# A decoder trunk with four mixers: gate banks released on their copy, another order of the convolution's transfers, and another order of the scan on VectorE and GpSimd

### What does this kernel compute?

```python
def causal_conv(u, buf, w, b):                       # M_CONV = 4
    up = jnp.concatenate([buf, u], axis=1)
    y = b
    for j in range(M_CONV):
        y = y + up[:, j:j + T] * w[j]
    return jax.nn.silu(y), up[:, T:]

def ssd_chunk(h, x, dt, a, Bm, Cm):                  # 128 prompt tokens, or the 4 of a sample
    cum = jnp.cumsum(a, axis=1)
    seg = jnp.exp(jnp.where(mask[None, :, :, None], cum[:, :, None, :] - cum[:, None, :, :], MASK_VALUE))
    CB = jnp.einsum('bnhs,bmhs->bnmh', Cm, Bm)
    intra = jnp.einsum('bnmh,bmhp->bnhp', CB * seg * dt[:, None, :, :], x)
    cross = jnp.einsum('bnhs,bhps->bnhp', Cm, h) * jnp.exp(cum)[..., None]
    w = jnp.exp(cum[:, -1:] - cum) * dt
    h_new = jnp.exp(cum[:, -1])[:, :, None, None] * h + jnp.einsum('bmhp,bmhs->bhps', x * w[..., None], Bm)
    return h_new, intra + cross

def mamba2_mixer(z, xbc, dt_raw, A_log, dt_bias, D_skip, conv_w, conv_b, norm_g, h0, conv_buf):
    xbc, new_buf = causal_conv(xbc, conv_buf, conv_w, conv_b)
    x, Bm, Cm = jnp.split(xbc, [M_INNER, M_INNER + M_GROUPS * M_STATE], axis=-1)
    ...
    h, y = chunked_scan(ssd_chunk, h0, (x, dt, a, Bm, Cm), pick_chunk(T, M_CHUNK))
    y = y + D_skip[:, None] * x
    y = y.reshape(B, T, M_INNER) * jax.nn.silu(z)
    y = rmsnorm(y.reshape(B, T, M_GROUPS, M_INNER // M_GROUPS)).reshape(B, T, M_INNER) * norm_g
    return y, h, new_buf

def trunk_layer(x, pos, lp, states, past):
    h = rmsnorm(x, lp['norm1'])
    (..., gates) = jnp.split(h @ lp['w_in'], SPLIT_POINTS, axis=-1)
    ...                                              # o_a, o_b, o_c, o_d: attention, retention, HGRN2, Mamba-2
    up = jnp.einsum('btnw,nwd->btnd', branches, lp['w_branch'])
    g = jax.nn.sigmoid(gates.reshape(B, T, N_BRANCH, D_MODEL))
    merged = jnp.sum(g * up, axis=2)
    x = x + merged @ lp['w_out']
    ff_gate, ff_up = jnp.split(rmsnorm(x, lp['norm2']) @ lp['w_gu'], 2, axis=-1)
    return x + (jax.nn.silu(ff_gate) * ff_up) @ lp['w_down'], ...
```

### Which lines change?

A gate's last row now releases its bank with its copy, and the sigmoid signals a semaphore of its own, `gate_ready`, for which GpSimd waits before it uses the gate. In retention, weights are asked for one tile later. In the convolution, the residual `xT` is read back behind the convolution's own inputs, and TensorE enters with 2 of 10 instead of 4 of 12 shares of its products done. In the scan, the update of the running state `hp` moves behind the sum of squares, the segment factors of the next tile behind the finished rows; in the last tile the decays of the sample states are summed and exponentiated before the states are turned, GpSimd decays the first half of the states once four of eight are turned, and the spread of B (`Bx`) moves behind the sum of squares.

```diff
@@ product rows @@
+        def gates_by(k):
+            gate = "gate" + table[k][0][2:]
+            return 1 + [name for name, _, _ in jobs if name[:4] == "gate"].index(gate)
@@ take_act, a gate's row @@
                 ins = act.activation(dst[:, at // P, t], bank[:, 0:HALF], ACT.Copy)
                 if at == 3 * P and half == 1:
-                    ach.link(act, ins)
-                    ins = act.activation(dst, dst, ACT.Sigmoid)
                     ins.then_inc(S("taken_act"), 1)
+                    act.wait_ge(S("taken_act"), taken_by(k)[1])
+                    act.activation(dst, dst, ACT.Sigmoid).then_inc(S("gate_ready"), 1)
                     act.preload_act_table_set(LN_EXP)
                     return
@@ merge @@
             pool.wait_ge(S("taken_act"), taken_by(k)[1])
+            pool.wait_ge(S("gate_ready"), gates_by(k))
@@ retention, sync @@
-                        if i >= 2:
-                            stream(sp, min(job0 + i - 1, job0 + 2), l)
+                        if i >= 3:
+                            stream(sp, job0 + i - 2, l)
@@ convolution @@
-            share_c = Share("wb20", [4] + [1] * 8)
+            share_c = Share("wb20", [2] + [1] * 8)
@@ convolution, sync @@
-                    sp.dma_start(xT[:, 0:4, :], saved_x[:, 0:4, :]).then_inc(S("x_left_back"), 16)
                     sp.dma_start(cst_in[0:24, :], inp["state_conv"][lay].rearrange("o b j n -> (o b j) n")).then_inc(S("conv_in"), 16)
                     sp.dma_start(xs_in, spill_x[:, SEQ:T].rearrange("(c p) t -> p c t", p=P)).then_inc(S("d_in"), 16)
                     sp.wait_ge(S("d_padded"), 1)
                     for half in range(2):
                         sp.dma_start(raw[:, half * 4:half * 4 + 4, 3:SEQ + 3],
                                      spill_x[half * 512:half * 512 + 512, 0:SEQ].rearrange("(c p) t -> p c t", p=P)).then_inc(S("d_in"), 16)
+                    sp.dma_start(xT[:, 0:4, :], saved_x[:, 0:4, :]).then_inc(S("x_left_back"), 16)
@@ scan, gpsimd @@
-                    pool.wait_ge(S("hs_turned"), 8)
                     for half in range(2):
+                        pool.wait_ge(S("hs_turned"), 4 * half + 4)
                         for q in range(4):
                             st = h0[:, half * 4:half * 4 + 4, q, :]
                             pool.tensor_tensor(st, st, bc(dec[:, q, half * 4:half * 4 + 4], 2, P), ALU.mult).then_inc(S("ssm_decayed"), 1)
@@ scan, tensor, last tile @@
+                            pe.wait_ge(S("a_spread"), 1)
+                            for qq in range(4):
+                                mm = pe.matmul(ps[0][:, 384 + qq * NB:384 + qq * NB + NB], y[0:NS, qq * P:qq * P + P], K("seqhot")[0:NS])
                             mm.then_inc(S("d_rows"), 1)
                             pe.wait_ge(S("ssm_in"), 64)
...
-                            pe.wait_ge(S("a_spread"), 1)
-                            for qq in range(4):
-                                mm = pe.matmul(ps[1][:, qq * NB:qq * NB + NB], y[0:NS, qq * P:qq * P + P], K("seqhot")[0:NS])
-                            mm.then_inc(S("ssm_decay_sums"), 1)
@@ scan, scalar, last tile @@
                             act.activation(qt, ps[0][:, 0:258], ACT.Copy).then_inc(S("d_rows_taken"), 1)
+                            act.activation(dec.rearrange("p q b -> p (q b)"), ps[0][:, 384:416], ACT.Exp).then_inc(S("ssm_decays"), 1)
                             for b in range(NB):
...
-                            act.wait_ge(S("ssm_decay_sums"), 1)
-                            act.activation(dec.rearrange("p q b -> p (q b)"), ps[1][:, 0:32], ACT.Exp).then_inc(S("ssm_decays"), 1)
@@ scan, vector @@
                             dve.wait_ge(S("d_rows_taken"), 1)
                             dve.tensor_tensor(xw_qt.rearrange("p (x d) -> p x d", x=2), qt[:, 0:P].rearrange("p (x d) -> p x d", x=2), bc(qt[:, 2 * P:2 * P + 2], 2, 64), ALU.mult)
-                            dve.wait_ge(S("ssm_decays"), 1)
-                            dve.wait_ge(S("hs_used"), 8)
-                            dve.tensor_tensor(Bx, bc(qt[:, P:2 * P], 1, NB), bc(K("hsel"), 2, P), ALU.mult).then_inc(S("b_spread"), 1)
                         else:
-                            if i == 0:
-                                L(dve, dve.tensor_copy(hp[:, :], ps[4][:, :]))
-                            else:
-                                L(dve, dve.tensor_tensor(v3(hp, P, 8), v3(hp, P, 8), bc(ec[:, 2, :], 2, 64), ALU.mult))
-                                L(dve, dve.tensor_tensor(hp[:, :], hp[:, :], ps[4][:, :], ALU.add))
+                            dve.wait_ge(S("d_out"), i + 1)
                         dve.wait_ge(S(f"z_in{i % 2}"), 16 * (i // 2 + 1))
                         L(dve, dve.tensor_tensor(v3(t, m, 8), v3(xn, m, 8), bc(dskip[0:m, :], 2, 64), ALU.mult))
                         L(dve, dve.tensor_tensor(t[0:m, :], t[0:m, :], ps[5][0:m, :], ALU.add))
+                        if last:
+                            dve.wait_ge(S("hs_used"), 8)
                         if i > 0:
...
                         dve.tensor_reduce(ss[0:m, :], v3(t, m, 2), AX, ALU.add).then_inc(S("d_sq"), 1)
-                        if not last:
-                            segments(i + 1)
+                        if last:
+                            dve.tensor_tensor(Bx, bc(qt[:, P:2 * P], 1, NB), bc(K("hsel"), 2, P), ALU.mult).then_inc(S("b_spread"), 1)
+                        elif i == 0:
+                            L(dve, dve.tensor_copy(hp[:, :], ps[4][:, :]))
+                        else:
+                            L(dve, dve.tensor_tensor(v3(hp, P, 8), v3(hp, P, 8), bc(ec[:, 2, :], 2, 64), ALU.mult))
+                            L(dve, dve.tensor_tensor(hp[:, :], hp[:, :], ps[4][:, :], ALU.add))
                         share.point("dve", dve)
                         share.point("dve", dve)
                         dve.wait_ge(S("d_rstd"), i + 1)
                         L(dve, dve.tensor_tensor(v3(y, m, 2), v3(y, m, 2), bc(ss[0:m, :], 2, 256), ALU.mult))
                         dve.tensor_tensor(y[0:m, :], y[0:m, :], gssm[0:m, :], ALU.mult).then_inc(S("d_y"), 1)
+                        if not last:
+                            segments(i + 1)
                         dve.wait_ge(S("d_y_turned"), i + 1)
```

More of the change, by code:

```diff
@@ L128 @@
 LN_EXP = "natural_log_exp_and_others"
-LAYER_SEMS = ("proj_ready", "taken_act", "gated", "weights_in0", "weights_in1", "dve_step", "act_step",
+LAYER_SEMS = ("proj_ready", "taken_act", "gated", "gate_ready", "weights_in0", "weights_in1", "dve_step", "act_step",
               "merged", "spilled0", "spilled1", "spilled2", "spilled3", "h_ready", "next_tile_in", "ret_stored", "hgrn_stored", "ssm_stored", "x_saved", "x_back", "x_left_back", "q_in",
@@ L2423, in _ @@
                         share.point("dve", dve)
-                        dve.wait_ge(S("d_out"), i + 1)
                         if last:
                             msk = K("qmask").rearrange("p (b t) -> p b t", b=NB)
+                            dve.wait_ge(S("d_out"), 5)
                             dve.tensor_copy(v3(y, NS, 8), bc(a[0:NS, 4, :], 2, 64)).then_inc(S("a_spread"), 1)
```

### Where does the old version spend its time?

The page is one execution under the profiler, slowest core; times in us unless marked ns, Lnnn a source line. Parts: engine busy times, 40 slices in busy tenths (PEclk is TensorE's granted clock), DMA queues, the critical chain, the costliest instruction groups (busy, mean ns, idle before and its releaser), DMA issues. The chain is left out here.

```text
span 3542.1 us, 45039 instructions
## 1 busy us (share of the span) xinstructions
PE 3277.5 (93%) x17822; PEld 2297.7 (65%) x17822; DVE 1760.9 (50%) x3079; ACT 778.3 (22%) x1700; POOL 677.3 (19%) x680
## 2 busy tenths in 40 slices
PE   4999899998998889999979988999999888999998
PEld 2644555577676768888846435455766676788886
DVE  2056488134535447665412573960345434566753
ACT  1123323122323221000001223231233232110000
POOL 0010221201221143342000003112012212333400
PEclk9999999999999999999989999999999999999999
DMA  4222255533223133222232214547231330322221
GB/s 131 75 99 76 72 193 193 195 108 130 87 72 116 40 99 96 72 89 73 65 103 78 85 67 142 179 138 268 75 123 64 102 97 14 128 89 72 89 69 70
DMA packets 272577, 366.05 MB, mean 103 GB/s; under 512 B 36862, under 2 KB 168830, under 8 KB 272228
## 3 DMA queue, kind: packets, MB, share of 16 engines
q1 hardware_dynamic: 231196, 260.81, 22.5%
q0 software_dynamic: 21504, 75.51, 6.4%
q10 hardware_dynamic: 19656, 26.75, 2.1%
HBM read 312.72 MB, written 50.31 MB: 102 GB/s over the span
## 5 line engine op out<-in xcount | busy, mean ns | idle before, releaser
L439 PE MATMUL ps<-hT,ring 128*128 128x272 f32 x3072 | 778.1, 405 | 39.2 <-ACT xT L487 19.4
L439 PEld LDWEIGHTS ps<-hT,ring 128*128 128x128 f32 x3072 | 579.0, 195 | 196.2 <-issue 48.7
L433 PE MATMUL ps<-ring,hT 128*128 128x512 f32 (+2 forms) x1440 | 613.2, 569 | 41.2 <-DVE hT L691 21.1
L433 PEld LDWEIGHTS ps<-ring,hT 128*128 128x128 f32 (+1 forms) x1440 | 248.2, 190 | 305.4 <-issue 272.9
L439 PE MATMUL ps<-branchT,ring 128*128 128x272 f32 x1024 | 261.9, 411 | 23.9 <-ACT arena L490 12.1
L2608 PE MATMUL ps<-hT,ring 128*128 128x272 f32 x1136 | 275.7, 392 | 0.0
L439 PEld LDWEIGHTS ps<-branchT,ring 128*128 128x128 f32 x1024 | 199.0, 199 | 80.9 <-ACT arena L490 13.8
L2608 PEld LDWEIGHTS ps<-hT,ring 128*128 128x128 f32 x1136 | 215.8, 190 | 44.5
L2608 PE MATMUL ps<-arena,ring 128*128 128x272 f32 x720 | 172.7, 393 | 7.0 <-SPq L214 7.0
L2608 PEld LDWEIGHTS ps<-arena,ring 128*128 128x128 f32 x720 | 136.6, 190 | 35.8 <-issue 7.8
L1020 DVE MAX8 branchT<-arena 32x8 f32<-32x2080 f32 x64 | 148.2, 2316 | 2.2
(11 more groups left out here) (489 smaller groups left out, 4728.7 us busy)
## 6 DMA issues: line engine op xcount, KB each, us to landing
ring<-in_w_in SPq DMA_DIRECT2D x44, 2048.0 KB, 7.8
ring<-in_w_gu SPq DMA_DIRECT2D x44, 1024.0 KB, 6.7
spill<-stage ACTq DMA_DIRECT2D x72, 256.0 KB
arena<-spill SPq DMA_DIRECT2D x16, 1024.0 KB, 5.7
ring<-in_w_branch SPq DMA_DIRECT2D x16, 1024.0 KB, 5.0
ring<-in_w_down SPq DMA_DIRECT2D x8, 1536.0 KB, 6.5
ring<-in_w_down SPq DMA_DIRECT2D x8, 1280.0 KB, 5.7
ring<-in_w_out SPq DMA_DIRECT2D x4, 2048.0 KB, 10.3
```

The costliest lines, as they stand in the source:

```text
L433: mm = pe.matmul(bank[0:m, 0:w], hT[:, c, t0:t0 + m], slot3(j)[:, c, 0:w], start=(c == 0), stop=(c == kn - 1))
L439: mm = pe.matmul(bank[:, 0:HALF], slot3(j)[:, c, at:at + P], src, start=(c == 0), stop=(c == kn - 1))
```

### How fast was the old version?

| | |
|---|---|
| Median of 3 runs | 3549.74 us (3544.90 to 3549.85) |
| The profiled execution: own time, span | 3543.99 us, 3542.1 us |
| PE busy | 3277.5 us, 93% of the span |
| DVE busy | 1760.9 us, 50% |
| ACT busy | 778.3 us, 22% |
| POOL busy | 677.3 us, 19% |
| DMA | 366.05 MB, mean 103 GB/s |

### What did the forecast say?

The prediction took TensorE, busy for 93% of the span, to set the time, so only its waits could be regained: 6 + 4.5 + 8 + 1, about 19 us, counted as 16 off 3549.7, giving 3534 us, range 3521 to 3546.

### Did it help?

Change in run time: -1.1%.

The kernel after takes 3510.22 us (median of 4 runs, 3501.53 to 3512.32), against 3549.32 us for the kernel before: ratio 0.9887, 95% interval 0.9875 to 0.9900, 1.1% faster.

A forecast was written before the change was run, and what follows sets the result against it.

The forecast's parts named there:

- the gate's bank: Scan: TensorE, freed from the table load and 2.02 us sigmoid, gets back 3 us per layer, 6 us in all.
- the finished rows of the tiles before the last: Scan, tiles 0 to 3: finished rows come about 1.2 us earlier; two tiles per layer waited, 4 to 5 us.
- the last tile: Scan: spread of B and two row operations leave the stretch behind the states; 4 us per layer, 8 in all.
- Outside the scan nothing was counted: Where two banks alternate, freeing the gate's bank mostly moves the wait to the next bank, as ScalarE takes nothing during the sigmoid.
- The scan's new order: Scan: earlier finished rows in tiles 0 to 3, 4.5 us, and a shorter last tile, 8 us.
- 3 of 19 us off: Whole kernel: the terms sum to about 19 us; since waits shift into each other, 16 us are counted.
- Retention and the convolution: Retention's later weights counted as nothing; convolution, TensorE entering with fewer products done, 0 to 4 us, counted as 1.
- The feared wait for weights in retention: Retention: weights streamed one tile later leave TensorE waiting some 12 us per layer, giving 3558 us; chance of slower 0.07.
- the wait behind ScalarE's copy: Convolution: TensorE enters earlier, then meets the same copy queued behind the first convolution on ScalarE; 0 to 4 us gained.

### Why was the prediction wrong?

**The main cause.** The change makes the scan 15.4 us shorter in each layer, 30.9 us in all; the two profiled executions differ by 32.4 us, the medians by 39.1 us. In each scan 9.7 us of that are shorter waits of TensorE (idle 20.5 to 10.7 us), and 5.7 us are matmuls that run faster: the same 793 traced matmuls took 154.7 us before and 149.0 us after, with the granted clock at 0.94 and 0.99 of 2.4 GHz. Before, TensorE stood for 5.1, 3.2 and 6.5 us in three places of a scan. Right behind these waits the granted clock was 0.50, 0.50 and 0.51 for 5.5, 5.6 and 3.6 us: 1.2 GHz. With these waits filled with 26 useless matmuls per layer, so that no wait ended sooner, the clock there was 1.00, the scan's own matmuls took 148.8 us in the first layer, and the kernel took 3537.8 us instead of 3548.1 (ratio 0.9973, 0.9962 to 0.9983). That shows the clock as a cost of its own beside the waits.

**The step that failed: the sum priced a wait at its length.** The prediction counted 3 us per layer at the gate's bank, 2.25 us at the finished rows of the tiles before the last, and 4 us in the last tile, 9.25 us of idle time per layer. The traces show 9.7 us. The waits were thus sized rightly in sum, and the half clock behind them, 5.7 us per layer or 11 us in all, was missing: it stood in no term. The row for it was in the trace of the kernel before: four records of a product took 2.18 us right behind the wait for the sigmoid, against 1.18 us when the wait was filled.

**The single terms were less right than their sum**, so that the sum of the waits came out is in part luck. Freeing the gate's bank was counted as 6 us of waits, all in the scan. Alone it took 5 us off the kernel (ratio 0.9986, 0.9976 to 0.9995), but idle time in a scan fell by 1.1 us only, from 20.5 to 19.4: TensorE ran on and waited for ScalarE's next copies, behind the same sigmoid. Outside the scan nothing was counted, because the wait would mostly move to the next bank; in HGRN2 it went, and idle time fell by 2.1 and 2.3 us. The scan's new order was counted as 12.5 us; alone it gave 22.7 us by the ratio (0.9936), 8.7 us of idle time in each scan and the rest by the clock.

**The last tile was the largest wait, and its way is read row by row.** VectorE behind the states, first in the kernel before, from the spread of B (line 2435) to the finished rows (line 2457):

```profile
1251.91 1.23 DVE L2435 TENSOR_TENSOR arena<-arena,cst 128x1024 f32<-128x1024 f32 x1 [13.04 <-ACT arena L2375]
1253.06 1.52 DVE L2443 TENSOR_TENSOR arena<-arena,layer_params 32x512 f32<-32x512 f32 x1
1254.62 0.68 DVE L2444 TENSOR_TENSOR arena<-arena,ps 32x512 f32<-32x512 f32 x1
1255.33 0.68 DVE L2446 TENSOR_TENSOR arena<-ps,arena 32x512 f32<-32x512 f32 x1
1256.04 0.99 DVE L2447 TENSOR_TENSOR arena<-arena 32x512 f32<-32x512 f32 x1
1257.06 1.41 DVE L2448 TENSOR_TENSOR arena<-arena 32x512 f32<-32x512 f32 x1
1258.51 1.42 DVE L2449 TENSOR_TENSOR arena<-arena 32x512 f32<-32x512 f32 x1
...
1261.23 1.14 DVE L2456 TENSOR_TENSOR arena<-arena 32x512 f32<-32x512 f32 x1 [0.60 <-ACT arena L2381]
1262.41 1.42 DVE L2457 TENSOR_TENSOR arena<-arena,layer_params 32x512 f32<-32x512 f32 x1
```

and in the kernel after:

```profile
1237.03 0.68 DVE L2445 TENSOR_TENSOR arena<-ps,arena 32x512 f32<-32x512 f32 x1 [10.59 <-PE ps L2318]
...
1240.23 0.68 DVE L2448 TENSOR_TENSOR arena<-arena 32x512 f32<-32x512 f32 x1
...
1241.55 1.20 DVE L2451 TENSOR_TENSOR arena<-arena,cst 128x1024 f32<-128x1024 f32 x1
1242.68 0.67 DVE L2460 TENSOR_TENSOR arena<-arena 32x512 f32<-32x512 f32 x1
1243.38 0.68 DVE L2461 TENSOR_TENSOR arena<-arena,layer_params 32x512 f32<-32x512 f32 x1
...
1244.12 0.37 PE L2325 MATMUL ps<-cst,arena 32*128 32x32 f32 x3 [1.50 <-DVE arena L2461]
```

GpSimd's decays, first before and then after:

```profile
1252.01 11.26 POOL L2218 TENSOR_TENSOR branchT<-branchT,arena 128x512 f32<-128x512 f32 x8 [48.17 <-ACT arena L2375]
...
1228.99 4.04 POOL L2224 TENSOR_TENSOR branchT<-branchT,arena 128x512 f32<-128x512 f32 x4 [36.39 <-PE ps L2309]
1235.16 4.49 POOL L2224 TENSOR_TENSOR branchT<-branchT,arena 128x512 f32<-128x512 f32 x4 [2.13 <-PE ps L2309]
```

The way is 11.9 us long before (1251.91 to 1263.83) and 7.0 us after (1237.03 to 1244.06). The spread of B now stands where VectorE would wait for ScalarE, two row operations and the decays are done ahead, and GpSimd's decays end at 1239.65 us instead of lying beside the whole way (1252.01 to 1263.27 us before), so that the last two operations take 0.67 and 0.68 us instead of 1.14 and 1.42. TensorE's wait there fell from 6.5 to 1.5 us, by 5 us where 4 us were counted.

**Nothing was lost between the parts.** The prediction took 3 of 19 us off because waits shift into each other. The bank's release alone gave 0.14%, the scan's order alone 0.64%, together 0.85% (0.70 to 1.00); the whole change gave 1.13% (1.00 to 1.25). The parts sum to 0.90% with the 0.12% of the edits in retention and in the convolution. That the whole came out above it fits the traces of the convolution, though the intervals do not prove it: with the bank's release and the scan's order it took 80.0 and 80.1 us in the two layers, against 78.1 and 77.9 us before, and 76.1 and 76.7 us in the whole change.

**The small terms.** Retention and the convolution were counted as 1 us and gave 4 us alone (ratio 0.9988, 0.9979 to 0.9997). The feared wait for weights in retention did come, as some 3 us in each layer for `w_branch` and not the 12 us of the prediction's slower case. But the later weight stream also let VectorE's tile land in time: a wait of VectorE of 4.3 us went in each layer, and TensorE's waits for VectorE's tiles fell from 5.4 to 1.6 us there. Retention became 1.9 and 1.8 us shorter in the whole change. In the convolution the wait behind ScalarE's copy stayed, as forecast: 8.0 us before, 7.7 after in the first layer. How its gain divides between the order of the transfers and the earlier entry was not tried.

### What carries over to other kernels?

Price a wait of TensorE at its length and at what its matmuls lose behind it: compare the same product's records right behind the wait with those elsewhere, and look at the granted clock in a window around it. Take that price with a spread, since equal waits did not always cost the same here. Where a wait can't be shortened, work put into it can pay too (0.27% here), and useless matmuls in it are a cheap way to measure the clock's share. Releasing a buffer earlier gains little where the next buffer is needed while the engine that empties it still stands in its own long instruction: here it took 1.1 us off TensorE's idle time in a scan, and 2.1 and 2.3 us in HGRN2, where the wait went.

### What did the runs show of the hardware?

TensorE's granted clock fell to half behind waits of 3.2 to 6.5 us (0.50, 0.50 and 0.51 for 3.6 to 5.6 us) and stayed at full where the waits were filled with matmuls that nothing reads (0.72 against 1.00 in the 12 us around them). The Trainium skill, "TensorE: Matmul & The Clock Gate", Part 1, says of this gate that "the default state is throttled, and activity releases the throttle"; the filled waits agree with it.

The length of a wait does not fix what the clock takes. With the scan's new order alone, a wait of 3.62 us stood in both scans, and in the 12 us around it the clock was 0.86 in the first and 0.72 in the second. A wait of 1.50 us in the last tile was followed by a lower clock in the kernel after (0.86 in 12 us) and not in the kernel without the edits in retention and in the convolution (1.00), whose scan is the same.

VectorE's row operations of 32 x 512 with both inputs in SBUF took 0.99 to 1.52 us beside GpSimd's decays, those with one input in PSUM 0.68 us in the same stretch, and without GpSimd all take 0.67 or 0.68 us. The Trainium skill, "SBUF — State Buffer", in the section on SBUF's two separate sides, says that such a VectorE operation and a GpSimd operation that reads SBUF lock the same pair of ports for a whole instruction; the rows agree, since only those with both inputs in SBUF took longer. GpSimd's eight decays, too, took 11.3 us before and 8.5 us after; the first four of them took 4.04 us after, while VectorE stood still.
